# Subtracting the low half of eight weight chunks on two engines: GpSimd beside VectorE in the attention heads of a transformer block

### What is the reference?

```python
h = rmsnorm(x, norm1_g[l])
proj = h @ w_in[l]
u, v_a, q, k, v_b = jnp.split(proj, splits, axis=-1)
y_a = chunked_spatial_gating(u, v_a, v_norm_g[l], w_s[l], b_s[l])
...
o = diff_attention(q, k, vb, lam, slopes)
o = rmsnorm(o, sub_norm_g[l]) * (1.0 - lam_init)
...
gates = jax.nn.sigmoid(h @ w_gate[l] + b_gate[l])
merged = g_a * (y_a @ w_up_a[l]) + g_b * (y_b @ w_up_b[l])
x = x + merged @ w_out[l]
...
x = x + hierarchical_moe(h2, w_rg[l], b_rg[l], w_re[l], b_re[l], w1[l], w3[l], w2[l])
```

### What does the change do?

Eight chunks, positions 13 to 20 (those that VectorE prepares in the head loop), are subtracted by two engines: VectorE does words 0 to 1023 of each partition, GpSimd words 1024 to 2047. Each waits for the same `hi_done`. GpSimd counts its results on the semaphore `pool_made`, which was `ws_masked` (the mask of `WS` counts as its first). TensorE waits for GpSimd's half at the fifth of the eight row tiles (k = 4) of the first block in the head loop, and for position 20 ahead of the whole chunk. Nothing else is different.

```diff
+SHARED_CHUNKS = range(13, 21)
...
             ada_weights(0, ADA_UNITS, inputs_used)
+            for pos in SHARED_CHUNKS:
+                s, half = pos % RAW_SLOTS, slice(CHUNK // 2, CHUNK)
+                pool.wait_ge(hi_done[s], pos // RAW_SLOTS + 1)
+                nc.gpsimd.tensor_tensor(LO[s][:, half], RAW[s][:, half], HI[copy_slot(pos)][:, half].bitcast(F32),
+                                        ALU.subtract).then_inc(E["pool_made"], 1)
             pool.wait_ge(E["yb_ready"], 4)
             context_squares()
...
                 ve.wait_ge(hi_done[s], t.next(f"split{s}"))
+                words = CHUNK // 2 if t.pos - 1 in SHARED_CHUNKS else words
                 V.tensor_tensor(LO[s][:, :words], RAW[s][:, :words], HI[t.hi[s]][:, :words].bitcast(F32),
                                 ALU.subtract).then_inc(lo_done[s], 1)
...
-            def tokens(s, block, o, col=0, w=256):
+            def tokens(s, block, o, col=0, w=256, wait=None):
...
                 for k in range(KT):
+                    if wait:
+                        wait(k)
                     ins = exact(o, hH[:, k, rows], hL[:, k, rows], wh[:, k, col:col + w], wl[:, k, col:col + w],
                                 k == 0, k == KT - 1)
...
+                def second_half(k, h=h):
+                    if k == KT // 2 and t.pos - 1 in SHARED_CHUNKS:
+                        pe.wait_ge(E["pool_made"], 2 + SHARED_CHUNKS.index(t.pos - 1))
+
                 if h < 4:
                     claim(b, "va_copied")
                     for blk in range(TB):
-                        ins = tokens(s, blk, bank2(b)[:, blk, :])
+                        ins = tokens(s, blk, bank2(b)[:, blk, :], wait=second_half if blk == 0 else None)
                 else:
                     claim(b, "ya_ready", 2 * (h - 4) + 1)
                     for m in range(2):
-                        ins = features(s, m * P, bank2(b)[:, m, :], hH, hL, S)
+                        ins = features(s, m * P, bank2(b)[:, m, :], hH, hL, S, second_half if m == 0 else None)
...
                 for n in range(4):
                     s = chunk()
+                    if t.pos - 1 in SHARED_CHUNKS:
+                        pe.wait_ge(E["pool_made"], 2 + SHARED_CHUNKS.index(t.pos - 1))
                     claim(b + n, "gate_ready" if n < 2 else "up_read")
```

More of the change, by code:

```diff
@@ L340, in build @@
             "ab_ready ft_ready mix_hi outb_ready mod_summed "
-            "pool_step ws_masked acc_ready").split()
+            "pool_step pool_made acc_ready").split()
         E = {n: sem(n) for n in names}
@@ L694, in _ @@
             nc.gpsimd.affine_select(out=WS[:], in_=WS[:], compare_op=ALU.is_ge, fill=0.0, base=0,
-                                    pattern=[[0, KT], [-1, P]], channel_multiplier=1).then_inc(E["ws_masked"], 1)
+                                    pattern=[[0, KT], [-1, P]], channel_multiplier=1).then_inc(E["pool_made"], 1)
             ada_weights(0, ADA_UNITS, inputs_used)
+            for pos in SHARED_CHUNKS:
[3 more added lines that the diff above has]
+                                        ALU.subtract).then_inc(E["pool_made"], 1)
             pool.wait_ge(E["yb_ready"], 4)
@@ L1981, in other_inputs @@
                         ins.then_inc(E["x_done"], 1)
-                pe.wait_ge(E["ws_masked"], 1)
+                pe.wait_ge(E["pool_made"], 1)
                 for i in range(2):
```

### Where does the old version spend its time?

One profiled execution on the slowest core, in us unless ns is written; L12 is line 12 of the kernel. 1 busy time (PEld: TensorE's weight loads), 2 busy tenths in 40 slices (PEclk: granted clock), 3 DMA queues, 4 the chain that ended last, 5 costly groups with the idle time before them and its releaser, 6 DMA issues.

```text
span 2239.3 us, 33230 instructions
## 1 busy us (share of the span) xinstructions
PE 2135.4 (95%) x14238; PEld 1792.8 (80%) x14238; DVE 1307.7 (58%) x1785; ACT 682.4 (30%) x935; POOL 254.3 (11%) x286
## 2 busy tenths in 40 slices
PE   7989997878899999999999999999999999999998
PEld 7878994545788788898598888889888888968998
DVE  5786535322687487342668566737854754556554
ACT  5444332101422121232732222224221212364333
POOL 2000301221100000300030000021000003002000
PEclk9999998999999999999999999999999999999999
DMA  9623766999765565422026475435645643305673
GB/s 304 226 95 105 258 214 258 412 414 404 257 201 174 143 198 158 123 87 76 1 76 196 115 204 153 145 91 149 190 133 159 188 120 116 113 21 158 171 196 116
DMA packets 381648, 387.19 MB, mean 173 GB/s; under 512 B 17897, under 2 KB 349150, under 8 KB 368446
## 3 DMA queue, kind: packets, MB, share of 16 engines
q1 hardware_dynamic: 352862, 303.79, 42.0%
q0 software_dynamic: 28048, 80.17, 11.7%
q10 hardware_dynamic: 592, 1.12, 0.1%
HBM read 431.14 MB, written 1.05 MB: 193 GB/s over the span
## 4 chain that ended last, share of the span: by engine, by line
PE 81%; DMA 7%; DVE 7%; ACT 3%; issue 1%; SPq 1%; DVEq 0%; ACTq 0%
PE B L1890 24%; PE B L1892 23%; PE B L1891 23%; DMA WB<-in_w 7%; PE B L2306 3%; DVE LO L755 2%; ACT HI L1453 1%; DVE HF L1111 1%; PE B L2641 1%; PE B L2023 1%; PE B L2615 1%; DMA XS<-in_ctx 1%; PE B L2625 1%; DVE hL L1099 1%; PE B L2523 0%
## 5 line engine op out<-in xcount | busy, mean ns | idle before, releaser
L1890 PE MATMUL B<-hH,HI 128*128 128x512 f32 (+1 forms) x1936 | 665.1, 344 | 13.2 <-DVE hL L1099 6.5
L1891 PE MATMUL B<-hL,HI 128*128 128x512 f32 (+1 forms) x1936 | 655.2, 338 | 0.0
L1892 PE MATMUL B<-hH,LO 128*128 128x512 f32 (+1 forms) x1936 | 654.9, 338 | 0.0
L755 DVE TENSOR_TENSOR LO<-RAW,HI 128x2048 fp32r<-128x2048 f32 (+3 forms) x218 | 443.7, 2037 | 118.8 <-ACT HI L1453 113.2
L1453 ACT ACTIVATE HI<-RAW 128x2048 fp32r<-128x2048 f32 (+3 forms) x218 | 368.7, 1693 | 344.8 <-PE B L1892 281.0
L1890 PEld LDWEIGHTS B<-hH,HI 128*128 128x128 f32 x1936 | 370.2, 191 | 63.5 <-issue 12.1
L1892 PEld LDWEIGHTS B<-hH,LO 128*128 128x128 f32 x1936 | 370.0, 191 | 39.8
L1891 PEld LDWEIGHTS B<-hL,HI 128*128 128x128 f32 x1936 | 370.2, 191 | 38.4 <-issue 1.2
L841 DVE SCALAR_TENSOR_TENSOR MACC<-MADW,CS,MACC 128x1024 f32<-128x1024 f32 x224 | 277.5, 1280 | 7.8 <-DMA MADW<-in_ada_w 2.2
L1890 PE MATMUL B<-aH,HI 128*128 128x512 f32 (+1 forms) x770 | 269.5, 350 | 0.0
L1892 PE MATMUL B<-aH,LO 128*128 128x512 f32 (+1 forms) x770 | 269.1, 349 | 0.0
(11 more groups left out here) (387 smaller groups left out, 2646.7 us busy)
## 6 DMA issues: line engine op xcount, KB each, us to landing
RAW<-in_ffn_w_gu SPq DMA_DIRECT2D x176, 512.0 KB, 5.2
MADW<-in_ada_w POOLq DMA_DIRECT2D x128, 512.0 KB, 3.9
WA<-in_w SPq DMA_DIRECT2D x31, 1024.0 KB
WB<-in_w SPq DMA_DIRECT2D x31, 1024.0 KB
W<-in_w SPq DMA_DIRECT2D x31, 1024.0 KB
RAW<-in_w_in SPq DMA_DIRECT2D x60, 512.0 KB, 4.9
RAW<-in_ffn_w_down SPq DMA_DIRECT2D x56, 384.0 KB, 3.6
RAW<-in_ffn_w_down SPq DMA_DIRECT2D x56, 320.0 KB, 4.2
```

The costliest lines, as they stand in the source:

```text
L755: V.tensor_tensor(LO[s][:, :words], RAW[s][:, :words], HI[t.hi[s]][:, :words].bitcast(F32), ALU.subtract).then_inc(lo_done[s], 1)
L1890: mm(o, wh, xh, start=first, stop=False, **more)
L1891: mm(o, wh, xl, start=False, stop=False, **more)
L1892: return mm(o, wl, xh, start=False, stop=last, **more)
```

### What were the times without the change?

| | |
|---|---|
| device time, median of 3 runs | 2240.32 us (2237.7 to 2242.0) |
| the profiled execution: its own time | 2241.04 us |
| its span | 2239.3 us |
| TensorE busy | 2135.4 us (95%) |
| VectorE busy | 1307.7 us (58%) |
| ScalarE busy | 682.4 us (30%) |
| GpSimd busy | 254.3 us (11%) |
| DMA | 387.19 MB, mean 173 GB/s |

### What was expected?

VectorE was taken to bound the touched stretch, 108 to 195 us; 4.6 - 0.1 + 0.8 + 1.2 = +6.5 us on the median 2240.3 gave 2246.8 us. Range 2242.0 to 2251.5, its own case 2243.4 to 2249.6.

### Did it help?

The kernel needs nearly the same time, 0.28% more.

The change makes the kernel slower: 2247.54 us median of 9 runs (2245.7 to 2248.36) against 2240.43 of 9 before (2237.7 to 2242.78), ratio 1.0028 with a 95% interval of 1.0019 to 1.0038. Run again later (the experiment `r_after`), it was 2246.94 against 2240.58, ratio 1.0029 (1.0019 to 1.0039). The forecast was 2246.8.

The account below looks back on a forecast made before the run.

Parts of the forecast that it names:

- What bounds the stretch: From 108 to 195 us VectorE bounds; its eight subtractions take 18.4 us; TensorE is close, 8.42 us busy per 9.66 head.
- The turns on the port, VectorE first: At each shared subtraction whole instructions alternate: VectorE's half ends at 1.22 us, GpSimd's at 3.48, then VectorE's next two-input operation.
- GpSimd's own time: GpSimd's subtraction of 128x1024 alone, estimated from sums of other shapes: 2.39 us, bounds 1.90 and 2.58.
- Heads 0 to 3: The square of VA behind VectorE's half waits for GpSimd: +1.14 us each, +4.6 in all.
- Heads 5 and 6: Line 931 reads PSUM beside GpSimd, but the cast to YAH behind it waits: +0.42 us each, +0.8 in all.
- The step to the gates: In head 7 TensorE's first gate matmul waits for both halves: +1.2 us.
- Head 4: Eight ZB operations with PSUM input hide GpSimd's turn, but TensorE's gating products limit the gain: -0.1 us.
- The way to the end: Behind the heads, the +6.5 us reaches the end in full, since no weight load could start earlier.
- GpSimd first: GpSimd starts before VectorE after each copy: +1.24 us in each of eight heads, +9.9, 2250.2 us; chance 0.22.
- The case of the other side (side by side): In the shared subtractions the engines do not exclude each other: -6.3 us, 2234.0 us; chance 0.06.
- The slack case: A shorter GpSimd turn or hidden VectorE waits in the heads leave +1 to +3 us: 2242.5 us; chance 0.11.
- the clock falling in most heads: TensorE's clock falls, it passes the 4.2 us it is ahead, both add: +11 or more, about 2252 us; chance 0.07.

Follow-up runs that it names:

- e1: The changed kernel without GpSimd's half and TensorE's waits for it; TensorE takes the high part there: 2229.44 us, ratio 0.9950 to before.
- e6: The kernel before, nothing shared, with VectorE's squares and sums of VA of heads 0 to 2 moved behind the next head's score reads: 2234.65 us, ratio 0.9979.
- e2: The changed kernel with GpSimd writing zeros over its half instead of subtracting, all waits kept; TensorE takes the high part there: 2230.41 us, ratio 0.9955.
- e3: The changed kernel with GpSimd taking only the last 256 words of each chunk instead of 1024: 2241.73 us, ratio 1.0007 to before.
- e8: The changed kernel with one wait added, so VectorE starts its half only when GpSimd's is done: 2252.19 us, ratio 1.0050 to before.
- e4: The changed kernel with only position 17, prepared in head 4, shared by halves: 2241.45 us, ratio 1.0000 to before.
- e5: The changed kernel with VectorE's squares and sums of VA of heads 0 to 2 moved behind the next head's score reads: 2238.38 us, ratio 0.9999 to before.

### Why was the prediction right?

- **What bounds the stretch.** Right: what VectorE lost or gained in the heads stood in the distance to the gates (+6.4 in the change, -8.2 in e1), but for head 4. TensorE had more room than I gave it: heads 1 and 2 of e6 last 8.14 and 8.15 us, less than the 8.42 that I counted as its busy time.
- **The turns on the port, VectorE first.** Right in kind and size. GpSimd's half ends 3.46 us after VectorE's start (forecast 3.48), the square 4.02 (4.03), the cast 3.73 (3.78). e2 shows that GpSimd's writes do not exclude VectorE and leaves its reads, e3 shows that the price goes by words, e8 that the order decides what is covered. VectorE's lead, taken from lags 0.07 us apart (the text of the rivals says 0.06), was 0.04 to 0.06 in the event; it was thin, and held in all sixteen heads of the two profiles.
- **GpSimd's own time**, the largest unknown: 2.35 us (e8) against 2.39 from two sums of other shapes.
- **Heads 0 to 3:** +4.3 against +4.6. Head 0 is 0.12 below, since line 816 of head 0 stands between the half and the square and no longer counts: its 0.10 us pass beside GpSimd's turn. **Heads 5 and 6:** +0.8 as forecast. **The step to the gates:** +1.18 for 1.2.
- **Head 4**, forecast as worth nothing although GpSimd's turn is hidden there: right in the second profile (+0.11) and in e4 (-0.02), where VectorE waits 1.09 and 0.97 us for TensorE's gating products. It was wrong in the first profile, where TensorE had its full clock back sooner, that wait is absent and the half is gained (-1.05). So the forecast had the path right, but what the path is worth hangs on the clock that TensorE was granted: 1.2 us lie between two executions of the same kernel. Which of the two cases most executions follow is not shown, so it is in part luck that the sum of the medians came out here.
- **The way to the end.** The stretch loses 6.4 us (5.2 in the first profile) and the medians 6.4 to 7.1: nothing clear of noise behind the gates takes it up. That its loads could not is inferred from the sums, not tried.
- **The rivals.** GpSimd first was wrong for the change. When it was made to go first, +9.9 became +10.9 (+11.4 in the heads, 1.42 each for 1.24; the rest is the added wait, told under e8). The case of the other side (side by side) would have given -6.3; e2, where the two do run side by side, gave -10.2: 8.2 in the heads, where head 4 and the step to the gates gained 1.1 and 0.8 where I had counted a gain of 0.1 and a loss of 0.2 (GpSimd's zeros take 0.95 us, not 2.4), and the rest behind them, with the higher clock in the gates. The slack case has no evidence, nor has the clock falling in most heads: the granted clock was 1.00 in heads 0 to 2, 5 and 6 of both profiles of the change. It did fall further in head 3 (0.78 to 0.81, before 0.87) without a price in that head.
- **The range.** The upper end of my own case, 2249.6, is 9.3 us above before; the terms named for it, 7.8 and 1.9, make 9.7. Nothing hangs on it.

### What carries over to other kernels?

Halving an operation between VectorE and GpSimd gained nothing here, where both halves read two tensors from SBUF: the halves ran one after the other, GpSimd's at nearly twice the price per word (2.35 us for 1.23), and the wait showed only as a longer row of whatever VectorE did next. Before sharing work, look at one place of the trace where both engines run, and list what VectorE does behind the shared operation: in these traces operations with an input in PSUM covered GpSimd's turn, while a copy, two-input operations in SBUF and even a scaling of two words ended the cover. Here the time lay elsewhere on the same engine, in a wait of 1.16 us per head that work already there could fill.

### What was not expected of the hardware?

- A `tensor_scalar` over two words waits for the end of GpSimd's turn (1.28 to 1.37 us for 0.17, e5). Its size does not help it.
- Less waiting and a higher granted clock came together: in e1 the gates ran 2.6 us faster though nothing in them was changed, at a mean of 0.93 instead of 0.84. It is no rule: e8 waits longest and has 0.87.
- Two executions of one program differ by 1.2 us in a single head, and the heads begin anywhere from 110.97 to 113.01 us (1.03 apart in two executions of the change), so a comparison of two traces should be made from a common event inside the stretch, not from the start.
